# Moving five weight-splitting passes to GpSimd and reordering ScalarE and VectorE around them

### Which function is being tuned?

```python
def first_block(x, mem, positions, g_mix, w_in, b_gate, ...):
    h = rmsnorm(x, g_mix[l])
    proj = jnp.einsum("bsd,de->bse", h, w_in[l])
    (q_s, k_s, v_s, q_d, k_d, v_d, q_i, k_i, w_i, q_m, gate_logits) = jnp.split(proj, split_points, axis=-1)
    o_swa = sliding_window_attention(rope(q_s), rope(k_s), v_s, sinks[l])       # 8 heads
    o_dsa = dsa_attention(rope(q_d), rope(k_d), v_d, rope(q_i), rope(k_i), w_i * idx_scale)  # top-64 keys
    m = rmsnorm(mem, g_mem[l])
    mkv = jnp.einsum("bmd,de->bme", m, w_mem_kv[l])
    o_mem = memory_cross_attention(q_m, mkv[:, :, 0], mkv[:, :, 1])
    gates = jax.nn.sigmoid(gate_logits + b_gate[l]).reshape(B, S, N_BRANCH, D_MODEL)
    merged = (gates[:, :, 0] * (o_swa @ w_proj_swa[l])
              + gates[:, :, 1] * (o_dsa @ w_proj_dsa[l])
              + gates[:, :, 2] * (o_mem @ w_proj_mem[l]))
    x = x + merged @ w_out[l]
    h = rmsnorm(x, g_mlp[l])
    x = x + jnp.square(jax.nn.relu(h @ w_mlp_in[l])) @ w_mlp_out[l]
    return rmsnorm(x, g_final)
# then second_block: two layers of SwiGLU, a gated mixer or sparse attention, and layer norms;
# the change does not touch it
```

### What was edited?

The low parts of gate units 4, 6, 8 and 10 and of the second MLP unit are made by GpSimd instead of VectorE. On VectorE the low part of gate 3 goes ahead of the first row maxima, and the remaining gate units and the low outputs are placed anew. On ScalarE the exponentials of group 1 go ahead of the copies of group 0, gate 6 is rounded after gate tile (4, 0), and gates 9 and 11 are rounded ahead of the copies of groups 2 and 3. In the output projection units 2 and 3 are rounded after the merge loop, and the low part of unit 2 is made after it too.

```diff
@@ -124,10 +124,10 @@
         ("G", 11, 0), ("G", 11, 1)]
 
 ACT1 = [("G", 1, 0), ("G", 1, 1), ("R", "gate", 4), ("E", 0), ("G", 2, 0), ("G", 2, 1), ("R", "gate", 5), ("G", 3, 0),
-        ("T", 0), ("E", 1), ("G", 3, 1), ("R", "gate", 6), ("G", 4, 0), ("O", 0), ("G", 4, 1), ("T", 1),
+        ("E", 1), ("T", 0), ("G", 3, 1), ("G", 4, 0), ("R", "gate", 6), ("O", 0), ("G", 4, 1), ("T", 1),
         ("R", "gate", 7), ("E", 2), ("G", 5, 0), ("G", 5, 1), ("R", "gate", 8), ("O", 1), ("G", 6, 0), ("G", 6, 1),
-        ("T", 2), ("R", "gate", 9), ("E", 3), ("G", 7, 0), ("G", 7, 1), ("R", "gate", 10), ("O", 2), ("G", 8, 0),
-        ("G", 8, 1), ("T", 3), ("R", "gate", 11), ("G", 9, 0), ("G", 9, 1), ("R", "pswa", 0), ("O", 3), ("G", 10, 0),
+        ("R", "gate", 9), ("T", 2), ("E", 3), ("G", 7, 0), ("G", 7, 1), ("R", "gate", 10), ("O", 2), ("G", 8, 0),
+        ("G", 8, 1), ("R", "gate", 11), ("T", 3), ("G", 9, 0), ("G", 9, 1), ("R", "pswa", 0), ("O", 3), ("G", 10, 0),
         ("G", 10, 1), ("R", "pswa", 1), ("G", 11, 0), ("G", 11, 1), ("R", "pdm", 0)]
 
 
@@ -215,8 +215,8 @@
 
 EXTRA = SPLIT
 LAST = {("wout", 3), ("md", MLP_CHUNKS - 1), ("so", 7), ("wo", 3)} | {("w2", f, FFN_CHUNKS - 1) for f in range(N_FFN)}
-SECOND = {("w3", 0, 0), ("sv", 1), ("w3", 1, 0), ("kv", 5), ("q", 0), ("w3", 3, 0)}
-BY_POOL = SECOND | {("pdm", 1)}
+SECOND = {("mu", 1), ("w3", 0, 0), ("sv", 1), ("w3", 1, 0), ("kv", 5), ("q", 0), ("w3", 3, 0)}
+BY_POOL = SECOND | {("gate", i) for i in (4, 6, 8, 10)} | {("pdm", 1)}
 
 
 def plan_split_slots():
@@ -1722,9 +1722,9 @@
             for ft in range(KT):
                 act.wait_ge(merged_raw, ft + 1)
                 act.activation(hT_hi[:, ft, :], gate_tile(ft), ACT.Copy, scale=0.5).then_inc(merged_rounded, 1)
-                if ft in (3, 4, 5):
-                    round_unit(("wout", ft - 2))
-            for name in (("mu", 0), ("mu", 1)):
+                if ft == 3:
+                    round_unit(("wout", 1))
+            for name in (("wout", 2), ("wout", 3), ("mu", 0), ("mu", 1)):
                 round_unit(name)
 
             def activate(b, done, func, cols):
@@ -2277,27 +2277,23 @@
             low_unit(("gate", 1))
             low_unit(("gate", 2))
             index()
+            low_unit(("gate", 3))
             maxima(0)
-            low_unit(("gate", 3))
             maxima(1)
             normalize(0)
-            low_unit(("gate", 4))
             select(0)
             low_unit(("gate", 5))
             normalize(1)
             low_out(0)
             maxima(2)
-            low_unit(("gate", 6))
             select(1)
+            low_unit(("gate", 7))
             normalize(2)
-            low_unit(("gate", 7))
+            low_out(1)
             maxima(3)
-            low_unit(("gate", 8))
-            low_out(1)
             normalize(3)
+            low_out(2)
             low_unit(("gate", 9))
-            low_out(2)
-            low_unit(("gate", 10))
             low_unit(("gate", 11))
             low_out(3)
             low_unit(("pswa", 0))
@@ -2332,10 +2328,10 @@
                 dve.sem_inc(frees(("mg", ft)), 1)
                 if ft:
                     low_merged(ft - 1)
-                if ft in (1, 4, 6):
-                    low_unit(("wout", ft // 3))
+                if ft in (1, 4):
+                    low_unit(("wout", ft // 4))
             low_merged(KT - 1)
-            for name in (("wout", 3), ("mu", 0), ("mu", 1)):
+            for name in (("wout", 2), ("wout", 3), ("mu", 0)):
                 low_unit(name)
 
             def split_hidden(tile, at_hid):
@@ -2711,6 +2707,8 @@
                            allow_slow_non_contiguous=True).then_inc(pos_in, 16)
             pool.dma_start(sinks[:], t["sinks"].partition_broadcast(P)).then_inc(sink_ld, 16)
 
+            for i in (4, 6, 8, 10):
+                low_unit(("gate", i))
             pool.wait_ge(tile_done, TILES[("T", 3, 3)][2] + 1)
             load_rows(2)
             low_unit(("pdm", 1))
@@ -2724,6 +2722,7 @@
             pool.wait_ge(merged_raw, KT)
             pool.memset(rel_rows[32:33, :], NEG).then_inc(fills, 1)
             pool.wait_ge(fills, 2)
+            low_unit(("mu", 1))
             load_rows(3)
 
             tile_copied(pool, ("rel",))
```

### What did one profiled run look like?

One profiled execution on the slowest core, in us unless ns is written; L12 is line 12 of the kernel. 1 busy time (PEld: TensorE's weight loads), 2 busy tenths in 40 slices (PEclk: granted clock), 3 DMA queues, 4 the chain that ended last, 5 costly groups with the idle time before them and its releaser, 6 DMA issues.

```text
span 1470.2 us, 25323 instructions
## 1 busy us (share of the span) xinstructions
PE 1429.9 (97%) x10484; PEld 1310.3 (89%) x10484; DVE 932.1 (63%) x1368; ACT 659.9 (45%) x834; POOL 73.2 (5%) x73
## 2 busy tenths in 40 slices
PE   7999999999999999999999999999999998999997
PEld 6999978998899999998889999999999886799996
DVE  5889487556665555667775556646555666765556
ACT  5667444433443344553343344334433557544342
POOL 0000130000110001000020000100000200100000
PEclk9999999999999999999999999999999999999999
DMA  7543554775676666564365656568556530465661
GB/s 251 162 144 116 187 184 156 227 222 200 203 265 222 198 198 202 185 191 169 129 210 188 194 199 218 169 187 258 189 184 199 161 132 2 147 223 186 191 198 58
DMA packets 191526, 268.43 MB, mean 183 GB/s; under 512 B 5740, under 2 KB 164752, under 8 KB 191182
## 3 DMA queue, kind: packets, MB, share of 16 engines
q1 hardware_dynamic: 186336, 250.05, 52.8%
q0 software_dynamic: 4224, 15.91, 3.2%
q10 hardware_dynamic: 878, 1.21, 0.3%
HBM read 261.92 MB, written 4.19 MB: 181 GB/s over the span
## 4 chain that ended last, share of the span: by engine, by line
PE 84%; DVE 9%; ACT 3%; DMA 2%; issue 1%; POOL 0%; DVEq 0%; ACTq 0%
PE bank L771 83%; DVE split L2031 2%; DMA ring<-in_ffn_w 2%; PE bank L794 2%; ACT split L1560 1%; DVE resid L2108 1%; DVE resid L2116 1%; DVE stats L2087 1%; DVE resid L2085 1%; ACT act_out L1583 0%; DVE arena L2627 0%; DVE stats L2045 0%; DVE arena L2228 0%; DMA resid<-in_x 0%; ACT arena L1632 0%
## 5 line engine op out<-in xcount | busy, mean ns | idle before, releaser
L2031 DVE TENSOR_TENSOR split<-ring,split 128x2048 fp32r<-128x2048 f32 x217 | 496.3, 2288 | 366.3 <-ACT split L1560 365.8
L771 PE MATMUL bank<-hT_hi,split 128*128 128x256 f32 (+1 forms) x3984 | 697.6, 278 | 2.9 <-DVE split L2031 2.0
L771 PEld LDWEIGHTS bank<-hT_hi,split 128*128 128x128 f32 (+1 forms) x3984 | 606.9, 188 | 11.0 <-issue 5.3
L1560 ACT ACTIVATE split<-ring 128x2048 fp32r<-128x2048 f32 (+1 forms) x224 | 428.3, 1913 | 345.4 <-PE bank L771 315.7
L771 PE MATMUL bank<-hT_lo,split 128*128 128x256 f32 (+1 forms) x1992 | 551.1, 277 | 0.0
L771 PEld LDWEIGHTS bank<-hT_lo,split 128*128 128x128 f32 (+1 forms) x1992 | 373.9, 188 | 2.2
L771 PE MATMUL bank<-split,hid_hi 128*128 128x512 f32 x992 | 286.5, 395 | 0.0
L771 PEld LDWEIGHTS bank<-split,hid_hi 128*128 128x128 f32 x992 | 182.9, 188 | 38.2 <-issue 0.8
L771 PE MATMUL bank<-split,hT_hi 128*128 128x256 f32 (+1 forms) x896 | 172.4, 292 | 3.8 <-DVE hT_lo L2075 1.8
L771 PE MATMUL bank<-split,hid_lo 128*128 128x512 f32 x496 | 158.3, 392 | 0.0
L771 PEld LDWEIGHTS bank<-split,hT_hi 128*128 128x128 f32 x896 | 140.5, 188 | 11.8 <-issue 6.3
(11 more groups left out here) (216 smaller groups left out, 955.6 us busy)
## 6 DMA issues: line engine op xcount, KB each, us to landing
ring<-in_ffn_w SPq DMA_DIRECT2D x132, 1024.0 KB, 5.3
ring<-in_w_in SPq DMA_DIRECT2D x19, 1024.0 KB, 5.3
ring<-in_w_mlp_in SPq DMA_DIRECT2D x16, 1024.0 KB, 5.7
ring<-in_w_mlp_out SPq DMA_DIRECT2D x16, 1024.0 KB, 5.0
ring<-in_sgu_w_in SPq DMA_DIRECT2D x16, 1024.0 KB, 5.4
ring<-in_sgu_w_out SPq DMA_DIRECT2D x8, 1024.0 KB, 5.0
ring<-in_kv_w SPq DMA_DIRECT2D x6, 1024.0 KB, 5.4
ring<-in_w_out SPq DMA_DIRECT2D x4, 1024.0 KB, 5.0
```

Of the source, the lines that this page charges most:

```text
L771: ins = pe.matmul(o, lhsT, rhs, start=start, stop=stop)
L1560: act.activation(halves(q if i is None else q + BODY, n)[0], ring[:, u % SLOTS, 0:n], ACT.Copy).then_inc(hi_ready, 1)
L2031: dve.tensor_tensor(lo, ring[:, u % SLOTS, 0:n], hi.bitcast(F32), ALU.subtract).then_inc(split_ready, 1)
```

### What were the times without the change?

| | |
|---|---|
| time, median of 3 | 1473.85 us (1471.96 to 1478.18) |
| profiled execution: its time, its span | 1471.96 us, 1470.2 us |
| busy share TensorE, VectorE, ScalarE, GpSimd | 97%, 63%, 45%, 5% |
| VectorE, ScalarE, GpSimd busy from 120 to 130 us | 9.31, 8.69, 0.00 of 10 us |
| TensorE busy from 140 to 180 us | 40 of 40 us |
| TensorE busy, granted clock from 210 to 220 us | 7.55 of 10 us, 0.83 |
| longest wait of TensorE from 130 to 140 us | 0.4 us, on a row maximum of VectorE |

### What was expected?

TensorE was taken to bound the kernel, at 97% of the span. The attention and gate stage loses 4 + 1.7 + 2 - 0.4, about 7 us, the output projection -1 to +1 us: 1481 us, range 1473 to 1486.

### What happened to the run time?

Run time went up by 1.4%.

| | time, median (range) | profiled execution | span |
|---|---|---|---|
| before | 1474.11 us (1471.96 to 1478.18) | 1471.96 us | 1470.2 us |
| changed | 1496.58 us (1490.82 to 1497.7) | 1494.49 us | 1492.7 us |

The changed kernel takes 1.0142 of the time before, 95% interval 1.0113 to 1.0171: about 22 us more.

What follows compares the result with a forecast made beforehand.

Steps and rivals of the forecast that it cites:

- ScalarE's order: Attention and gate stage: group 1's exponentials ahead of group 0's copies make TensorE wait some 4 us, where nothing hides it.
- the clock behind it: After that wait in the attention stage: a lower granted clock, as after an earlier 2.45 us gap, loses about 1.7 us.
- the rounding of gate 11: Attention and gate stage: put ahead of the copies of group 3, it adds perhaps 1.5 us.
- the rounding of gate 9: Attention and gate stage: put ahead of the copies of group 2, it adds perhaps 0.5 us.
- The passes on GpSimd: Attention and gate stage: four low parts moved free about 9 us of VectorE, end before TensorE needs them, neither cost nor gain.
- a wait of 0.4 us on a row maximum: Attention and gate stage: TensorE's largest wait there, the only thing the relieved VectorE should remove, 0.4 us gained.
- The output projection: VectorE loses one 2.29 us subtraction; TensorE waits longer before the third unit, less before the last: -1 to +1 us.

### Why was the prediction wrong?

The forecast was 1481 us, range 1473 to 1486, and the kernel took 1496.58 us against 1474.11. The direction was right and the size was not: 22 us slower instead of 7. Three parts of the change cost time, and each was put back alone: ScalarE's order returned 9.0 us (1487.65 us), VectorE's and GpSimd's attention stage 8.8 us (1487.79 us), the output projection's late rounding 6.9 us (1489.65 us), or 5.4 us when its pass on GpSimd went back as well (1491.19 us). 9.0 + 8.8 + 5.4 = 23.2 us, the whole loss within the scatter of the runs. In the timelines of the two profiled executions, which differ by 22.5 us, the same parts come to 8.3, about 5 and 5.4 us; 0.8 us stem from before 90 us and 2.5 from behind 249 us. The forecast priced the first part nearly right and the other two at about nothing.

**ScalarE's order: right.** The forecast said that the exponentials of group 1, put ahead of the copies of group 0, make TensorE wait some 4 us for a bank, with about 1.7 us lost to the clock behind it, and that the rounding of gate 11 adds 1.5 us. Traced: a wait of 3.94 us, 2.7 us more before the next value products, and a gap of 1.42 us. The swap of that one pair in the kernel before cost 5.2 us (1479.77 us), and the whole order 9.0 us. The 0.5 us forecast for the rounding of gate 9 can't be told apart, as TensorE came to those transposes late for another reason. This part was sized to within 2 us, and it is less than half of the loss.

**The passes on GpSimd: the step that failed.** The forecast said that four low parts moved from VectorE to GpSimd neither cost nor gain, because they end well before TensorE needs those units, and that only a wait of 0.4 us on a row maximum would go. It looked at the wrong engine, and that wait stayed, at 0.30 us. A GpSimd pass of 4.6 us held up certain VectorE instructions until it ended: a negation of 128x8 values took 3.19 us instead of 0.17, eight normalizations 6.54 us instead of 2.19, and TensorE waited 2.38 us with the transposes behind them. That wait is 2.2 to 2.4 us in all four traces with these passes on GpSimd and at most 0.24 us in the other four. With the four passes back on VectorE, which then had 9 us more to do, the kernel took 1490.8 us, 5.8 us less; the changed kernel's timeline shows about 3 us of it, and the rest is not located. The Trainium skill, page "SBUF — State Buffer", section "Who interferes with whom", says that a VectorE instruction with two SBUF inputs, or in a mode that uses both port pairs, which a scalar operation may enter, contends with GpSimd and that whichever issues first keeps the shared pair for the whole instruction. The trace agrees: the held instructions end within 0.03 us of GpSimd's pass (100.27 and 100.24 us), and the row maxima that read their scores from PSUM run beside the same pass at 0.35 us each, as the one before it began (0.34).

**The early low part of gate 3: a step left out.** It was in the diff, and the forecast gave it no price. It stands ahead of the first row maxima, so TensorE's next scores waited 1.67 us for a bank. In the five traces that keep it TensorE lost 2.2 us at this place three times, and 3.8 and 5.1 us in the two in which 1.2 GHz followed the wait. Putting this, with VectorE's other small moves, back as well took the time from 1490.8 to 1487.8 us, 3.0 us.

**The output projection: wrong by 5 us or more.** The forecast was -1 to +1 us: VectorE has 2.29 us less to do, and TensorE waits longer before the third unit and less before the last. From the last 24 matmuls of the branches to the third transposes of the norm TensorE took 36.2 us before and 41.6 after. The waits did not balance: 2.45 us before the last unit became 4.05 us before the third, with more matmuls at 1.2 GHz behind it (three pairs of 1.05 us instead of one), and TensorE came to the norm 2.5 us further behind. The other half lies one load further. The second MLP unit takes the ring slot of the third projection unit, and its load starts only when the low part of that unit is made; it was issued 10.4 us after the load of the first MLP unit, before 6.3. So the load, the rounding (232.38 us) and then GpSimd's pass (234.43 to 239.08 us) came late, and the pass fell on the norm, where it held a product of 128x1 values for 3.22 us instead of 0.22. TensorE's transposes waited 2.33 us instead of 0.58, and the matmuls behind them ran slow for another 1.1 us.

With the early rounding back and the pass still on GpSimd, the pass began at 228.50 us, the product took 0.58 us, that stretch 35.6 us and the kernel 1489.65 us. Over all traces the stretch takes 40.4 to 42.2 us in the four with the late rounding and 35.6 to 36.2 us in the four without. So it is the late rounding that costs, in about equal parts by TensorE's wait for the third unit and through the pass that it delays. The late rounding with that pass on VectorE was not run, so the two halves are read from one timeline.

**What stays open.** By the timelines of the two profiled executions TensorE is 20.0 us behind at 249 us, and the spans differ by 22.5. The rest, 2.5 us, lies behind the changed part. Most of it arises in the 45 us from 1210 us, where the granted clock averaged 0.89 against 0.96 over the same stretch before; none of the changed lines acts there. In the traces of the experiments everything behind that point differs from the kernel before by -0.9 to +4.7 us, so the rest isn't put down to the change.

### What carries over to other kernels?

Work moved to GpSimd is free only if VectorE has no instruction in that time that GpSimd's pass can hold and that TensorE soon waits for (one hold of 3.0 us cost TensorE 0.3 us, another of about 4.4 us cost it 2.5): look for short VectorE rows with long durations that end together with a GpSimd row, since held time shows as busy and not as a wait. Where TensorE never waits, ask of every reordering on another engine which PSUM bank or ring slot it frees later, and follow that one step further, to the next load and to what the load feeds. Price every moved line of the diff, also the one that seems only a shift.

### What did the runs show of the hardware?

A gap of about 3.94 us in TensorE's work, where the exponentials stood ahead of the copies, was followed by the clock level of 1.2 GHz in all six traces that have it, but not at the same moment: in the changed kernel the clock was already 0.50 when work resumed, and with VectorE's stage put back the first matmuls still ran at full pace and it fell about 1.2 us later. The two gate tiles behind the gap took 8.3 us in the one and 7.3 us in the other, against 5.6 us before.

Shorter gaps were followed by that level in some traces and not in others. Behind 2.45 us before the last unit of the output projection the clock averaged 0.83 over 10 us in the kernel before, and two matmuls took 1.05 us; with the exponentials alone moved ahead of the copies, the same gap left it at 1.00 and two took 0.62. Behind 2.38 us before the transposes of group 2 it stayed at 1.00 in the changed kernel; behind 2.20 us at the same place, in the kernel with the output projection put back, it averaged 0.66 from 146 to 156 us. Behind the wait of about 1.7 us at 93 us it averaged 1.00 from 92 to 102 us in the changed kernel and 0.66 with the four gate passes back on VectorE. The same wait can so differ by 2 us or more in price from run to run, which may be part of the scatter of 7 us among the runs of the changed kernel.
